# A hybrid decoder layer on eight cores: the load order of the first stage, the wait of the weights' low halves, the instruction ranks, and 14 rows between two cores

### What does this kernel compute?

```python
h = concatenate([meta, x])
u = rmsnorm(h, attn_pre_norm)
q_g, k_g, v_g, a_g, b_g, z_g, q_s, k_s, v_s = split(u @ w_in)
y_g = gated_deltanet(q_g, k_g, v_g, a_g, b_g, z_g, ...)   # 4 heads of 128, chunked, recurrent over positions
y_s = stick_breaking(q_s, k_s, v_s, sb_norm_w)            # 8 heads of 64, causal, sees all positions before
h = h + rmsnorm(concatenate([y_g, y_s]) @ w_out, attn_post_norm)
f = conv_glu_ffn(rmsnorm(h, ffn_pre_norm), w_up, conv_w, conv_b, w_down)   # causal conv of 3, hidden width 2816
return (h + rmsnorm(f, ffn_post_norm))[16:]
```

### Which lines change?

Three things change, all of them in the first stage or in the shares.

1. Arm d owns 316 rows instead of 302 and arm b 228 instead of 242. Arm c keeps 254 rows and its last row moves on by 14; arms f, e and a are as they were.
2. In the schedule the three constants C are loaded first of all; the row tiles wait for them; the first three weight tiles are loaded behind the third row tile. The split of every weight tile, but for the small one called AB, waits for the norm factor of tile 2 (X1) and the scaled rows of tile 1 (XS). The assumed durations of the loads change with it.
3. All ranks are new ones, for every arm and engine.

```diff
-    Arm("d", [302], False, ...
+    Arm("d", [316], False, ...
...
-    Arm("b", [242], False, ...
+    Arm("b", [228], False, ...
...
         RANKS = {
...
-            "b": {"PE": "T4 X2 T3 T1 O KS A3 SP A1 T5 F1 V T2 QN2 OT P FO",
+            "b": {"PE": "A3 A1 T1 KS V O F1 X2 QN2 T5 FO T4 SP T3 T2 OT P",
...
-                  "SP": "C LB SI FL SO SPILL XL WL C2 MS LX ST LC"},
+                  "SP": "LB XL WL C ST C2 SI SO SPILL MS LC FL LX"},
...
         def takes(what):
             kind = what[0]
+            if kind == "C":
+                return [("SP", 1.4), ("DMA", 3.2), ("LAG", 2.0)]
             if kind == "XL" and what[1] < SPARE:
-                return [("SP", 0.6), ("DMA", 1.5), ("LAG", 4.0)]
+                return [("SP", 0.5), ("DMA", 1.4 if what[1] or HEAD > 64 else 0.3), ("LAG", 2.4)]
             if kind == "WL" and what[1] < NL:
-                return [("SP", 0.6), ("DMA", 0.4 if what[1] == AB else 1.5), ("LAG", 2.0)]
+                return [("SP", 0.55), ("DMA", 0.3 if what[1] == AB else 1.4), ("LAG", 2.2)]
...
         for t in range(NT):
-            add(("XL", t), t in (3, 4) and ("WL", 3), t >= SPARE + 2 and ("X2", t - SPARE - 2 if t < SPARE + 4 else t - 2, 1))
             if t == 0:
                 add(("C",))
-            if t >= 1 and t - 1 < 3:
-                add(("WL", t - 1))
+            add(("XL", t), t == 0 and ("C",), t in (3, 4) and ("WL", 3), t >= SPARE + 2 and ("X2", t - SPARE - 2 if t < SPARE + 4 else t - 2, 1))
+            if t == SPARE - 1:
+                for i in range(3):
+                    add(("WL", i), ("XL", t))
             if t == 3:
                 for i in range(3, NL):
                     add(("WL", i), i >= 4 and ("WS", i - 4))
                     if i == 4:
                         add(("C2",), ("C",))
                 for i in range(NL):
-                    add(("WS", i), ("WL", i))
+                    add(("WS", i), ("WL", i), i != AB and ("X1", 2), i != AB and ("XS", 1))
```

More of the change, by code:

```diff
@@ L70 @@
     Arm("e", [382], False, [(0, 2), (2, 4), (4, 7)], [(0, 3), (3, 7)], [(4, 7), (2, 4), (0, 2)]),
-    Arm("d", [302], False, [(0, 2), (2, 4), (4, 7), (7, 10)], [(0, 3), (3, 7), (7, 10)], [(7, 10), (4, 7), (2, 4), (0, 2)]),
+    Arm("d", [316], False, [(0, 2), (2, 4), (4, 7), (7, 10)], [(0, 3), (3, 7), (7, 10)], [(7, 10), (4, 7), (2, 4), (0, 2)]),
     Arm("c", [254], False, [(0, 3), (3, 6), (6, 9), (9, 12)], [(0, 3), (3, 8), (8, 12)], [(9, 12), (6, 9), (3, 6), (0, 3)]),
-    Arm("b", [242], False, [(0, 3), (3, 6), (6, 9), (9, 11), (11, 14)], [(0, 3), (3, 9), (9, 14)],
+    Arm("b", [228], False, [(0, 3), (3, 6), (6, 9), (9, 11), (11, 14)], [(0, 3), (3, 9), (9, 14)],
         [(11, 14), (9, 11), (6, 9), (3, 6), (0, 3)]),
```

### What did one profiled run look like?

How to read it: one execution, slowest core, us unless ns; L and a number is a source line. 1 busy time by engine, 2 the same in 40 slices (tenths; PEclk the granted TensorE clock), 3 DMA queues, 4 the chain that set the end, 5 groups by cost and what they waited for, 6 DMA issues and landing times. The chain is left out here.

```text
span 934.1 us, 17768 instructions; the slowest of 8 cores (868.8 to 934.1 us)
## 1 busy us (share of the span) xinstructions
PE 842.4 (90%) x6734; PEld 746.1 (80%) x6734; DVE 564.3 (60%) x990; ACT 488.7 (52%) x942; POOL 311.2 (33%) x436
## 2 busy tenths in 40 slices
PE   3999999899998799858999999999769999999993
PEld 3888889788887688636878877878459999999993
DVE  4645589779847943314455254444643799998432
ACT  5768655776588447413323232323366766666431
POOL 2536434525466432210243232323300344444001
PEclk9899999999999999959999999999979999999997
DMA  8667794653444433005034031000066267665631
GB/s 264 157 143 157 144 189 106 134 161 95 132 100 124 124 100 95 17 22 166 7 129 137 1 94 51 1 1 1 1 199 232 64 180 195 196 197 172 206 103 45
DMA packets 100922, 108.34 MB, mean 116 GB/s; under 512 B 31051, under 2 KB 84811, under 8 KB 100833
## 3 DMA queue, kind: packets, MB, share of 16 engines
q1 hardware_dynamic: 100833, 107.16, 41.9%
HBM read 86.39 MB, written 20.74 MB: 115 GB/s over the span
## 5 line engine op out<-in xcount | busy, mean ns | idle before, releaser
L1505 PE MATMUL bg_ring<-bx_u,bg_kept 128*128 128x388 f32 (+6 forms) x728 | 121.4, 320 | 3.3 <-DVE bg_out L1259 3.3
L2486 PE MATMUL bf_b_acc<-bf_u_hi,bf_w_hi 128*128 128x244 f32 x416 | 116.7, 280 | 0.0
L2486 PE MATMUL bf_b_acc<-bf_u_hi,bf_w_lo 128*128 128x244 f32 x416 | 114.7, 276 | 0.0
L2486 PE MATMUL bf_b_acc<-bf_u_lo,bf_w_hi 128*128 128x244 f32 x416 | 114.3, 275 | 0.0
L1505 PEld LDWEIGHTS bg_ring<-bx_u,bg_kept 128*128 128x128 f32 (+1 forms) x728 | 104.7, 187 | 11.8 <-DVE bg_out L1259 4.2
L1505 PE MATMUL bg_ring<-bx_u,bg_left 128*128 128x388 f32 (+2 forms) x600 | 102.0, 328 | 2.2 <-DVE bg_out L1259 2.1
L1949 POOL TENSOR_TENSOR bs_a_row<-bs_a_row,bs_c_row 128x768 f32<-128x768 f32 (+2 forms) x40 | 56.7, 1418 | 135.0 <-DVE bs_c_row L2046 135.0
L1505 PEld LDWEIGHTS bg_ring<-bx_u,bg_left 128*128 128x128 f32 x600 | 96.5, 194 | 4.0 <-DVE bg_out L1259 2.8
L1259 DVE SCALAR_TENSOR_TENSOR bg_out<-bg_ring,bg_conv_w,bg_out 128x384 f32<-128x384 f32 (+2 forms) x120 | 68.1, 568 | 33.5 <-ACT bg_out L1039 30.3
L2486 PEld LDWEIGHTS bf_b_acc<-bf_u_lo,bf_w_hi 128*128 128x128 f32 x416 | 79.0, 190 | 0.1
L2486 PEld LDWEIGHTS bf_b_acc<-bf_u_hi,bf_w_hi 128*128 128x128 f32 x416 | 78.5, 189 | 0.1
(11 more groups left out here) (271 smaller groups left out, 1996.2 us busy)
## 6 DMA issues: line engine op xcount, KB each, us to landing
bx_raw<-w_units SPq DMA_DIRECT2D x34, 512.0 KB, 4.6
bf_w_more<-w_units SPq DMA_DIRECT2D x34, 512.0 KB, 4.4
bu_d<-bx_u SPq DMA_DIRECT2D x16, 512.0 KB, 7.2
bg_region<-bproj SPq DMA_DIRECT2D x26, 256.0 KB, 4.5
bx_raw<-w_in SPq DMA_DIRECT2D x12, 512.0 KB, 3.8
bx_u<-bu_d SPq DMA_DIRECT2D x4, 1536.0 KB, 8.9
bx_raw<-h SPq DMA_DIRECT2D x10, 512.0 KB, 4.4
bproj<-bg_out SPq DMA_DIRECT2D x24, 192.0 KB, 2.7
```

What stands on the lines that cost most here:

```text
L1505: last = nc.tensor.matmul(to, weights(tile, wt)[:, k, 0:m], u[:, p, b % 2, k, cols], start=(j == 0), stop=(j == len(parts) - 1))
L2486: last = nc.tensor.matmul(result(r)[:, 0:n], w[:, s, k], right(k, v), start=(first and i == 0), stop=(final and i == len(parts) - 1))
```

### What were the times without the change?

| what | value |
|---|---|
| time, median of 3 executions | 935.54 us (933.39 to 938.11) |
| time of the profiled execution | 938.32 us |
| its span, slowest core (core 2, arm b) | 934.1 us |
| spans of cores 0, 4, 1, 5 (arms f, e, d, c) | 877.0, 868.8, 914.9, 886.4 us |
| spans of cores 6, 3, 7 (arm a) | 915.7, 924.8, 925.6 us |
| TensorE busy on core 2 | 842.4 us, 90% |
| VectorE, ScalarE, GpSimd busy on core 2 | 60%, 52%, 33% |
| L2486 matmuls of arms b and d in the third stage, up and out projection | 3 groups of 416 each |
| the same line, down projection (arm d) | 3 groups of 176 each |

### What did the forecast say?

The slowest core sets the time, with TensorE busiest. After rows and earlier loads, arms a, d and b end near 921, 918 and 922 us; the slowest gives a 923 us span, plus 1.5 us: 924.5 us, range 915 to 933.

### Did it help?

Slower: a run takes 0.64% more time than it did.

The kernel became slower: 942.82 us against 935.11 us for the kernel before (medians of 12 executions each), a ratio of 1.0064 with a 95% interval of 1.0042 to 1.0087. The forecast was 924.5 us. In each execution compared here core 6 or core 7, both with arm a, ended last; of the kernel before, core 2 ended last in 22 of the 27 executions that ran beside the experiments. Disturbed executions, in which one die is longer at a lower granted clock or the time is over 1.5% above the fastest, are left out of the ratios, of the medians per core and of the experiments' times.

What follows compares the result with a forecast made beforehand.

Steps and rivals of the forecast that it cites:

- the one on the loads of arm a: First stage: with constants and rows loaded first, arm a begins some 5 us earlier, keeps most, ends near 921 us.
- the new ranks worth a few microseconds either way: All arms: the new ranks may move each arm by a few microseconds, faster or slower.
- strongest way to be slower: Arm b's first stage gets 17 us longer from new ranks and later weight splits; the time is 941 us.
- The rows moved: Third stage: 14 columns at 0.43 ns in 1,776 matmuls make 10.7 us; arm b falls to about 923.5 us.
- That core 2 set the time before and that arm a or d takes over from it: Whole kernel: core 2 (arm b) is slowest, arm a's cores 8.5 us behind; the gain ends where a or d takes over.
- the earlier begin of arm d: First stage, core 1: constants and rows ahead of weights let arm d begin some 12 us earlier, ending near 918 us.

### Why was the prediction wrong?

**The main cause.** The kernel is slower (942.8 against 935.1 us) because of the new fixed order of instructions in the first stage of arm a, which runs on three of the eight cores. It leaves TensorE idle for longer: on core 7 for 69.8 us against 54.3 us with the old order, at 441 and 442 us busy; core 3 shows 16 us more and core 6 8 us more. With that arm's schedule alone put back and everything else left as changed, its cores went from 934 to 939 us back to 927 to 929 us, and the kernel from 1.0064 (1.0042 to 1.0087) of the time of the kernel before to 0.9971 of it (0.9941 to 1.0001).

**The step that failed** was the one on the loads of arm a: that it would begin its projections some 5 us earlier, keep most of it, and end near 921 us, with the new ranks worth a few microseconds either way. Neither half held. Arm a began 2 to 3 us later instead of 5 earlier; nine small tables moved ahead of its weights, but putting the old order of the first loads back did not bring the begin back on two of three cores, so the reason is open. And rules and ranks are not details that move an arm by a little: the schedule is a list made item by item, and by the function itself the new load order alone, with the old ranks, gives another item at 309 of the 426 places of TensorE's list in arm a. Crossed runs show the size, with everything outside arm a as changed: new rules and old ranks give arm a's cores 950 to 951 us (3 executions), old rules and new ranks 951 to 962 us (4 executions), both new 934 to 939 us, both old 927 to 929 us. So the new rules with the assumed durations, as they work on the whole order, cost some 23 us, and the new ranks gave back only some 14 of them. The prediction had named a longer first stage through the ranks as its strongest way to be slower, but on arm b and at a price of 17 us; it came on arm a, at 15 us in the profiled executions and 9 us in the medians with that arm put back. Arm b's first stage ended where it had (422.0 against 422.2 us), so of its begin, 2.2 us earlier, nothing was kept in that execution.

**The rows moved.** The second miss is a mis-sized term. Fourteen columns fewer in 1,776 matmuls of arm b were to give 10.7 us, from the slope between 244 and 304 columns, 0.43 ns a column. Its third stage became 4.1 us shorter, with the first stage changed as well as with it kept. The slope does not hold downwards: 302, 254, 242 and 228 columns take 139.8, 119.1, 113.8 and 111.5 ns each, so the last 14 columns give 2.3 ns instead of 6. Upwards it held, and more: arm d's third stage grew from 289.4 to 303.2 us, where 10.7 us were expected. The right size alone would have taken the forecast for core 2 from 922 to about 929 us; its median was 932.5 us, and in the changed kernel's trace its second stage was 3.7 us longer than before (276.3 against 272.6), for which no run gives the cause. This miss would have been enough without arm a's: with arm a put back the kernel took 937.0 us, mostly set by core 2, still above the 933 us at which the range ended. With arm a and arm b as before, only the rows of arms b and d and the schedules of the other arms changed, the kernel took 935.18 us (0.9958, 0.9924 to 0.9992): all that was left of the forecast gain of 1.1% is 0.4%.

**What held.** That core 2 set the time before and that arm a or d takes over from it was right: arm a's cores ended last. So was the earlier begin of arm d (27.1 against 37.4 us). In that trace it was kept, with its first stage ending at 359.3 us against 368.6; in six more traces with the same order the stage ended at 358.3 to 367.2 us, so it was not always kept. It paid for part of the new rows, and the core still went from 912 to 925 us in the medians, where 918 was forecast.

**What stays open.** Of the three parts of the new rules (load order, wait of the weight splits, assumed durations) one is out: the wait changes nothing in the changed kernel, since without it the function lays out the same lists for every arm. Whether the load order or the assumed durations cost arm a its 23 us was not run; by themselves both displace its list, the load order at 309 of 426 places of TensorE's and the durations at 141. That the waits of TensorE for VectorE are longer because such pairs stand closer together was read from the waits, not tried by moving single items. And the granted clock in arm a's last projections differs between executions (0.64 to 0.74 over the traces of the old and the new order), which moves the end of the stage by several microseconds in either; what sets it, no run tells.

### What carries over to other kernels?

Where a fixed order is made by a list schedule (items placed one after another, by rank, as soon as the rules allow them), rules and ranks are one thing: after any change of a rule look at the order of every program that it touches, also of those that did not need the change, and take the new order only for programs that measure shorter with it. Laying out the lists with one rule at a time costs no run and shows which rules do anything at all; here one of them did nothing. In a trace, compare idle time between landmarks rather than ends, which the granted clock moves as well. When eight cores end within 20 us of one another, a gain on the slowest is worth the distance to the next one at most, and a loss on any of them is paid in full. And a price per column taken above a size need not hold below it: ask what else, here perhaps the weight load of every matmul, takes that long.

### What did the runs show of the hardware?

In the third stage each matmul has its own load of 128x128 weights, and its spacing by moving columns was, over stretches at full granted clock: 228 columns 111.5 ns (7.36 us for 66), 242 columns 113.8, 254 columns 119.1, 302 columns 139.8, 316 columns 144.7 and 382 columns 175.6. From 254 to 382 columns that is 0.44 ns a column; from 242 down to 228 it is 0.16. (The up projections, two columns wider, have 111.7 ns at 230, 113.3 at 244, 139.2 at 304 and 147.2 at 318.) Between 780 and 850 us of core 2, in the narrow case, the weight loads show as busy for 70.00 of 70 us and start every 111 ns; but they show as busy all the time at 318 columns too (40.00 of 40 us on core 1), so this share does not prove that they set the spacing. The Trainium skill, page "TensorE: Matmul & The Clock Gate", sections "LDWEIGHTS (loading the stationary operand)" and "Back-to-back issue gap", says that a weight load takes its columns divided by 1.2 in nanoseconds, and that the spacing of load and matmul pairs is set by both. By that page 128 columns take an estimated 107 ns; the trace agrees in so far as 111.5 ns is the lowest spacing seen, close above it. That the weight load is what flattens the slope is thus likely and not shown; whether a still narrower arm b would gain anything more, no run here shows.

Arm a's first stage shows what the granted clock costs: the same 960 matmuls of its last projections kept TensorE busy for 101.78 us at a mean granted clock of 0.73 in one execution and for 109.07 us at 0.67 in another.
